# The end of a decoder layer: the last tile but one is finished by three engines, and a few transfers and small steps are moved

### What is the reference?

```python
def reference(...):                    # per layer, for the prompts and for the samples
    cond = silu(c) @ w_ada + b_ada     # -> shift, scale, gate
    h = x * (1 + scale) + shift
    z = h @ w_in                       # 1024 -> 3328: q, k, v, g of attention and of retention
    o_a = sink_attention(q_a, k_a, v_a)            # window 128, learned sinks
    o_r, S = retention_chunks(rotary(q_r), rotary(k_r) * 128 ** -0.5, v_r)
    mixed = concat([o_a * silu(g_a), group_norm(o_r) * gn_w * silu(g_r)])
    y = mixed @ w_out
    r = alpha * x + gate * y
    return (r - mean(r)) * rsqrt(var(r) + 1e-5) * ln_w + ln_b, caches, states
```

### What was edited?

- In the last slot (`U - 1`) ScalarE multiplies `x` of unit `U - 2` by alpha, and GpSimd adds it to that unit's rows. In the step behind it ScalarE takes the mean and the sum of squares of these rows by two passes with `accum_out`, in place of scaling them.
- `finish_last` gates both halves of the last unit, adds, takes the moments, and ends the LayerNorm of units `U - 2` and `U - 1` on VectorE. Rows of the last unit are in `rB`. Both units are stored in halves.
- The loads of the value cache, four in slot 9, are two each in slots 10 and 11.
- In the sample unit the store of unit 14's rows is issued behind the state store of step 9, no longer ahead of the first one; GpSimd waits for VectorE's clamp of the cache scores before it adds the rotation of unit 17.
- ScalarE scales unit 1's rows behind the first exponential of slot 4, and GpSimd takes unit 1's power after the two row operations of unit 0.
- The modulation of group 6 is taken in slots 17 (chunks 0 to 2) and 18 (3 to 7), no longer 18 alone.

```diff
             return sld[:, 2 * u - 4:2 * u - 2, :].rearrange("p a b -> p (a b)")
-        return ot[:, u % 2, :]
+        return rB[:] if u == U - 1 else ot[:, u % 2, :]
 
...
     TORDER = [(0, c) for c in range(5)] + [(1, c) for c in range(5)] + [gc for u in sorted(TSLOT) for gc in TSLOT[u]]
-    HSLOT = {0: [(1, 0, 2), (1, 2, 4), (1, 4, 6), (1, 6, 8)], 4: [(2, 0, 4)], 5: [(2, 4, 8)], 7: [(3, 0, 4)], 8: [(3, 4, 8)], 15: [(5, 0, 5), (5, 5, 8)], 18: [(6, 0, 5), (6, 5, 8)],
+    HSLOT = {0: [(1, 0, 2), (1, 2, 4), (1, 4, 6), (1, 6, 8)], 4: [(2, 0, 4)], 5: [(2, 4, 8)], 7: [(3, 0, 4)], 8: [(3, 4, 8)], 15: [(5, 0, 5), (5, 5, 8)], 17: [(6, 0, 3)], 18: [(6, 3, 8)],
              20: [(7, 0, 4)], 21: [(7, 4, 8)], 24: [(8, 0, 4)], 25: [(8, 4, 8)]}
...
 
+        def row_sums_by_scalar(u):
+            e.wait_ge(p_res, 2)
+            e.wait_ge(p_qk, U)
+            e.wait_ge(a_shl, at(u - 2))
+            e.activation(out=rA[:], in_=o_rows(u), func=AF.Identity, scale=-1.0 / 1024, accum_out=ngm[u % 2]).then_inc(a_mom, 1)
+            e.wait_ge(a_mom, 1)
+            e.activation(out=rA[:], in_=o_rows(u), func=AF.Square, bias=ngm[u % 2], accum_out=ssq).then_inc(a_mom, 1)
+
         def fold_group_weight(k):
...
             evacuate_va(u + 1)
-            scale_out(1)
 
...
                 e.activation(out=Eb[:, 0, :], in_=banks(4), func=AF.Exp, scale=0.125).then_inc(a_Ec, 1)
+                if u == EARLY:
+                    scale_out(1)
                 if u == EARLY + 1:
...
                 if u == U - 1:
+                    e.wait_ge(d_x[(u - 1) % 2], 16 * ((u - 1) // 2 + 1))
+                    e.activation(out=xt[:, (u - 1) % 2, :], in_=xt[:, (u - 1) % 2, :], func=AF.Copy, scale=ALPHA).then_inc(a_xs, 1)
                     scale_out(u - 2)
...
                 evacuate_mixT(u - 1, 1)
-                scale_out(u - 2)
+                row_sums_by_scalar(u - 2)
 
...
 
-        def finish_last(u):
+        def rows_moments_other(u):
+            e.wait_ge(a_mom, 2)
+            e.wait_ge(p_rsl, u - 1)
+            e.tensor_scalar(vpl[u % 2], ssq, 1.0 / 1024, LN_EPS, ALU.mult, ALU.add).then_inc(v_vpl, 1)
+
+        def rows_scale(u):
             o = o_rows(u)
-            e.wait_ge(d_x[u % 2], 16 * (u // 2 + 1))
-            e.wait_ge(d_y[u % 2], y_before(u))
+            step(e.scalar_tensor_tensor(o, o, ngm[u % 2], lnw_bc[:], ALU.add, ALU.mult))
+
+        def rows_finish(u, done):
+            o = o_rows(u)
+            e.wait_ge(p_rsl, at(u))
+            after_steps()
             for nh in range(2):
                 c = slice(nh * 512, (nh + 1) * 512)
-                e.wait_ge(t_y, at(u) + nh)
-                step(e.tensor_tensor(o[:, c], bank(nh), gbc[:, c], ALU.mult))
-                after_steps()
-                step(e.scalar_tensor_tensor(o[:, c], xt[:, u % 2, c], ALPHA, o[:, c], ALU.mult, ALU.add))
-                after_steps()
-                step(e.bn_stats(st_ln[:, nh * 6:(nh + 1) * 6], o[:, c]))
+                e.scalar_tensor_tensor(o[:, c], o[:, c], rsl[u % 2], lnb_bc[:, c], ALU.mult, ALU.add).then_inc(done, 1)
+
+        def gate_half(u, nh):
+            c = slice(nh * 512, (nh + 1) * 512)
+            e.wait_ge(t_y, at(u) + nh)
+            step(e.tensor_tensor(o_rows(u)[:, c], bank(nh), gbc[:, c], ALU.mult))
+
+        def add_half(u, nh):
+            o = o_rows(u)
+            c = slice(nh * 512, (nh + 1) * 512)
+            after_steps()
+            step(e.scalar_tensor_tensor(o[:, c], xt[:, u % 2, c], ALPHA, o[:, c], ALU.mult, ALU.add))
+
+        def sum_half(u, nh):
+            after_steps()
+            step(e.bn_stats(st_ln[:, nh * 6:(nh + 1) * 6], o_rows(u)[:, nh * 512:(nh + 1) * 512]))
+
+        def finish_last(u):
+            e.wait_ge(d_x[u % 2], 16 * (u // 2 + 1))
+            e.wait_ge(p_qk, U)
+            gate_half(u, 0)
+            gate_half(u, 1)
+            add_half(u, 0)
+            add_half(u, 1)
+            sum_half(u, 0)
+            rows_moments_other(u - 1)
+            sum_half(u, 1)
             after_steps()
...
             e.tensor_scalar(vpl[u % 2], mv_ln[:, 1:2], LN_EPS, None, ALU.add).then_inc(v_vpl, 1)
-            step(e.scalar_tensor_tensor(o, o, mv_ln[:, 0:1], lnw_bc[:], ALU.subtract, ALU.mult))
+            e.wait_ge(a_shl, u - 1)
+            step(e.tensor_scalar(ngm[u % 2], mv_ln[:, 0:1], -1.0, None, ALU.mult))
             after_steps()
-            e.wait_ge(p_rsl, at(u))
-            for nh in range(2):
-                c = slice(nh * 512, (nh + 1) * 512)
-                e.scalar_tensor_tensor(o[:, c], o[:, c], rsl[u % 2], lnb_bc[:, c], ALU.mult, ALU.add).then_inc(v_last, 1)
+            rows_scale(u - 1)
+            rows_scale(u)
+            rows_finish(u - 1, v_rows)
+            rows_finish(u, v_last)
 
...
                     gate_out(u - 1)
-                    residual(u - 1)
-                    row_stats(u - 1)
                     update_state(u)
...
 
+        def add_residual(u):
+            o = o_rows(u)
+            e.wait_ge(a_xs, 1)
+            for nh in range(2):
+                c = slice(nh * 512, (nh + 1) * 512)
+                e.wait_ge(v_gy if nh else v_gy0, at(u))
+                e.tensor_tensor(o[:, c], o[:, c], xt[:, u % 2, c], ALU.add).then_inc(p_res, 1)
+
         def row_rstd(u):
...
                 decay_keys(u + 1)
-                row_rstd(1)
                 e.wait_ge(v_lnr, EARLY - 2)
                 affine_bias(0)
+                row_rstd(1)
             elif u in (EARLY, EARLY + 1):
...
                 affine_bias(u - 2)
+                e.wait_ge(v_Ecc, 1)
                 rotate_add(u + 1)
...
                 bias_rows(u - 2)
+                if u == U - 1:
+                    add_residual(u - 1)
                 row_rstd(u - 1)
             elif u == U:
-                affine_bias(u - 2)
                 row_rstd(u - 1)
...
                 e.dma_start(out=kTc, in_=ckT).then_inc(d_kc, 16)
+            if u in (10, 11):
                 e.wait_ge(p_ones, 2)
-                for j in range(4):
+                for j in range(2 * u - 20, 2 * u - 18):
                     e.dma_start(out=va1c[:, 4 * j:4 * j + 4, :, 0:64],
...
                     e.dma_start(out=yp[1, (NT - 1) * 128:NT * 128, nh * 512:(nh + 1) * 512],
-                                in_=ot[:, (U - 1) % 2, nh * 512:(nh + 1) * 512]).then_inc(d_y[(U - 1) % 2], 16)
+                                in_=o_rows(U - 1)[:, nh * 512:(nh + 1) * 512]).then_inc(d_y[(U - 1) % 2], 16)
             elif u == EARLY:
                 store_y(0)
-            elif u == SM or u >= U - 1:
+            elif u == U - 1:
                 store_y(u - 2)
+            elif u == U:
+                for nh in range(2):
+                    e.wait_ge(v_rows, nh + 1)
+                    e.dma_start(out=yp[1, (NT - 2) * 128:(NT - 1) * 128, nh * 512:(nh + 1) * 512],
+                                in_=ot[:, (U - 2) % 2, nh * 512:(nh + 1) * 512]).then_inc(d_y[(U - 2) % 2], 16)
             if live and u != SM and u < U - 1:
...
                     if it == 2 + 16 - NSL:
+                        store_y(u - 2)
                         load_x(u + 1)
```

More of the change, by code:

```diff
@@ L192, in build_program @@
     mv_ln = scr[:, 72:74]
+    ssq = scr[:, 86:87]
     vpl = [scr[:, 78:79], scr[:, 79:80]]
@@ L343, in build_program @@
     (a_ct, a_wo, a_esink, a_hT, a_T, a_kf, a_vf, a_vr, a_va, a_tg, a_Ec, a_Ep, a_Sbf, a_mixR, a_mixT, a_qkrT, a_on,
-     a_En, a_Ecc, a_Sbs, a_oT, a_uT, a_shl, a_m0, a_th) = sems(
+     a_En, a_Ecc, a_Sbs, a_oT, a_uT, a_shl, a_m0, a_th, a_xs, a_mom) = sems(
         "a_ct a_wo a_esink a_hT a_T a_kf a_vf a_vr a_va a_tg a_Ec a_Ep a_Sbf a_mixR a_mixT a_qkrT a_on "
-        "a_En a_Ecc a_Sbs a_oT a_uT a_shl a_m0 a_th")
+        "a_En a_Ecc a_Sbs a_oT a_uT a_shl a_m0 a_th a_xs a_mom")
     (v_scT, v_scG, v_cond, v_g0, v_gS, v_gnwf, v_hTs, v_P, v_gy0, v_gy, v_lnr, v_Ec, v_Ep, v_S, v_vpe, v_rot, v_gc, v_mixA, v_vpl,
-     v_sg, v_lnc, v_En, v_Ecc, v_Snw, v_last, v_step, v_m0, v_rq, v_sh, v_xs) = sems(
+     v_sg, v_lnc, v_En, v_Ecc, v_Snw, v_last, v_step, v_m0, v_rq, v_sh, v_xs, v_rows) = sems(
         "v_scT v_scG v_cond v_g0 v_gS v_gnwf v_hTs v_P v_gy0 v_gy v_lnr v_Ec v_Ep v_S v_vpe v_rot v_gc v_mixA v_vpl "
-        "v_sg v_lnc v_En v_Ecc v_Snw v_last v_step v_m0 v_rq v_sh v_xs")
-    p_ones, p_qk, p_ks, p_rstd, p_rsl, p_vm4, p_lnw, p_yout, p_rq = sems("p_ones p_qk p_ks p_rstd p_rsl p_vm4 p_lnw p_yout p_rq")
+        "v_sg v_lnc v_En v_Ecc v_Snw v_last v_step v_m0 v_rq v_sh v_xs v_rows")
+    p_ones, p_qk, p_ks, p_rstd, p_rsl, p_vm4, p_lnw, p_yout, p_rq, p_res = sems("p_ones p_qk p_ks p_rstd p_rsl p_vm4 p_lnw p_yout p_rq p_res")
     def pe_program(e):
@@ L1804, in sp_program @@
         e.wait_ge(d_y[0], 16 * 17)
-        e.wait_ge(d_y[1], 16 * 15)
+        e.wait_ge(d_y[1], 16 * 16)
     with nc.Block() as block:
```

### What does the profiler show before the change?

One profiled execution on the slowest core, in us unless ns is written; L12 is line 12 of the kernel. 1 busy time (PEld: TensorE's weight loads), 2 busy tenths in 40 slices (PEclk: granted clock), 3 DMA queues, 4 the chain that ended last, 5 costly groups with the idle time before them and its releaser, 6 DMA issues.

```text
span 672.5 us, 14104 instructions; the slowest of 8 cores (664.5 to 672.5 us)
## 1 busy us (share of the span) xinstructions
PE 600.3 (89%) x4180; PEld 304.5 (45%) x4180; DVE 513.5 (76%) x1428; ACT 340.7 (51%) x559; POOL 348.8 (52%) x228
## 2 busy tenths in 40 slices
PE   0049999999999997999999799999999999999981
PEld 0024455445454553555554345454545555555540
DVE  1011888589978978999977589876977897789997
ACT  0023267366556742455585447575555664455540
POOL 4010351256576665556666056654655565466774
PEclk9999999999999998999999899999999999999996
DMA  8999999882583349236547955832553322222232
GB/s 133 210 187 175 210 196 223 185 255 80 137 247 101 118 113 102 68 92 211 183 112 255 316 153 124 227 96 88 171 143 101 87 87 88 87 87 87 80 87 110
DMA packets 68546, 97.68 MB, mean 145 GB/s; under 512 B 44056, under 2 KB 50392, under 8 KB 66040
## 3 DMA queue, kind: packets, MB, share of 16 engines
q1 hardware_dynamic: 61480, 81.58, 43.4%
q0 software_dynamic: 6992, 15.21, 14.9%
HBM read 79.99 MB, written 24.38 MB: 155 GB/s over the span
## 4 chain that ended last, share of the span: by engine, by line
PE 77%; DMA 9%; DVE 6%; issue 3%; POOL 2%; ACT 2%; POOLq 0%; DVEq 0%; another core or an unknown queue 0%; SPq 0%; ACTq 0%
PE ps L365 37%; PE ps L431 14%; PE ps L386 10%; DMA wsb_q<-w_q 6%; PE ps L408 4%; PE ps L464 3%; PE ps L416 2%; PE ps L497 1%; DVE Eb L1236 1%; DMA srs<-sld 1%; PE ps L500 1%; PE ps L454 1%; DMA xT_s<-srT 1%; PE ps L677 1%; PE ps L696 1%
## 5 line engine op out<-in xcount | busy, mean ns | idle before, releaser
L431 PE MATMUL ps<-wog,mixT 128*128 128x512 bf16 x512 | 115.7, 379 | 1.1 <-DMA mixT<-mixed 1.1
L1483 POOL TENSOR_TENSOR ot<-ot,lnb_bc 128x1024 f32<-128x1024 f32 x30 | 70.9, 2364 | 42.3 <-DVE ot L1191 40.3
L1499 POOL TENSOR_TENSOR scr<-scr,smalls_s 128x4 f32<-128x4 f32 x33 | 33.8, 1024 | 102.3 <-DVE scr L1158 88.4
L1505 POOL TENSOR_TENSOR qkr<-rA,rB 128x1024 bf16<-128x1024 f32 x29 | 74.2, 2557 | 16.1 <-DVE rB L1137 11.4
L431 PEld LDWEIGHTS ps<-wog,mixT 128*128 128x128 bf16 x512 | 49.9, 98 | 61.0 <-issue 1.2
L1478 POOL TENSOR_TENSOR ot<-ot,lnw_bc 128x1024 f32<-128x1024 f32 x30 | 70.9, 2362 | 1.9 <-ACT ot L888 1.9
L1493 POOL TENSOR_TENSOR scr<-scr,smalls_s 128x1 f32<-128x1 f32 x33 | 28.4, 861 | 77.2 <-DVE scr L1207 77.2
L386 PE MATMUL ps<-hT,wsb_q 128*128 128x512 bf16 x224 | 56.4, 401 | 2.0 <-DMA wsb_q<-w_q 2.0
L365 PE MATMUL ps<-wsb_vr,hT 128*128 128x512 bf16 x232 | 56.3, 387 | 0.8 <-DVE Sst L1317 0.8
L365 PE MATMUL ps<-wsb_qr,hT 128*128 128x512 bf16 x232 | 55.1, 380 | 0.0
L365 PE MATMUL ps<-wsb_kr,hT 128*128 128x512 bf16 x232 | 54.8, 379 | 0.0
(11 more groups left out here) (205 smaller groups left out, 1201.7 us busy)
## 6 DMA issues: line engine op xcount, KB each, us to landing
xT_s<-xT SPq DMA_DIRECT2D x8, 2048.0 KB, 12.1
xt<-xp SPq DMA_DIRECT2D x32, 512.0 KB, 4.7
yp<-ot SPq DMA_DIRECT2D x29, 512.0 KB, 3.1
tabt<-tabs SPq DMA_DIRECT2D x29, 128.0 KB, 4.4
wog<-wada POOLq DMA_DIRECT2D x3, 1024.0 KB, 24.8
sld<-wada POOLq DMA_DIRECT2D x2, 1024.0 KB, 43.3
sld<-srT SPq DMA_DIRECT2D x8, 256.0 KB, 4.7
xT_s<-srT SPq DMA_DIRECT2D x8, 256.0 KB, 6.5
```

What stands on the lines that cost most here:

```text
L431: ins = e.matmul(bank(bk + nh), mixT[:, u % 2, kc, :], wog[:, kc, nh * 512:(nh + 1) * 512], start=kc == 0, stop=kc == 7)
L1483: e.tensor_tensor(o, o, lnb_bc[:], ALU.add).then_inc(p_yout, 1)
L1499: e.tensor_tensor(rstd, vpe, smalls[:, 16:20], ALU.pow).then_inc(p_rstd, 1)
L1505: e.tensor_tensor(qkr(u).rearrange("p h d -> p (h d)"), rA[:], rB[:], ALU.add).then_inc(p_qk, 1)
```

### How fast was the old version?

| | us |
|---|---|
| time, median of 3 (lowest 675.06, highest 693.96) | 675.54 |
| the profiled execution's own time | 674.07 |
| its span on the slowest core (core 1) | 672.5 |
| PE busy | 600.3 (89%) |
| DVE busy | 513.5 (76%) |
| POOL busy | 348.8 (52%) |
| ACT busy | 340.7 (51%) |
| chain that ended last: PE, DMA, DVE | 77%, 9%, 6% of the span |

### Faster or slower?

The changed kernel takes 665.72 us (median of 4 runs, 665.01 to 668.11), the kernel before 675.37 us (median of 4, 675.06 to 693.96) in the same comparison.

A forecast was written before the change was run, and what follows sets the result against it. The prediction took TensorE to bound the middle and the last two units' LayerNorm on VectorE, GpSimd and ScalarE the last 12 us; 1.5 + 3.3 + 1.7 + 1.0 - 0.5 = 7.0 off 675.5 gave 668.5 us, range 664.5 to 672.5.

The forecast's parts named there:

- slot 10: Middle of the kernel: with two loads per slot, TensorE's 3.6 us wait for VectorE's late clamp goes; gain 3.3 us.
- the sign of slot 17: Group 6's modulation: ScalarE may wait for its transfer ahead of the copy TensorE needs; loss 0.5 us.
- the size of slot 4: Earlier exponential and clamp remove TensorE's 0.8 us wait for the state and a little more; gain 1.0 us.
- The tail: End of the kernel: VectorE's last pass ends at 668.1 in place of 670.0; gain 1.5 us.
- The sample unit: Finished rows' store no longer delays the state stores and loads, on which TensorE waits 2.6 us; gain 1.7 us.
- The slower case: TensorE loses 5 us in slot 17, and slots 10 and 11 each bring a 3.6 us late clamp; near 678 us.

### Why was the prediction right in sign and range, and which of its steps missed?

Forecast were 668.5 us, 7.0 less; measured were 665.7, 9.5 less. The sign, the range and the mechanism in slot 10 held; its size, the sign of slot 17 and the size of slot 4 did not.

**The main cause** is in slot 10, in the middle of the kernel and not at its end. Before, GpSimd issued four cache loads in a row (3.53 us) and so began two passes of 2.36 and 2.33 us late, over VectorE's clamp of the previous block's scores. That clamp, bf16 with both inputs in SBUF, then took 4.75 us in place of 0.68, TensorE stood 3.6 us, and on six of eight cores it went on at half clock. With the loads split two and two, and nothing else changed, the kernel took 670.27 us against 676.19. With the loads left in place, but GpSimd made to wait for the clamp, it took 670.69 against 676.19: the overlap is the cause, not the issuing.

Of such an overlap the Trainium skill (SBUF — State Buffer, "Who interferes with whom") states that a VectorE instruction with two SBUF inputs contends with a GpSimd instruction that reads SBUF. The traces agree: 4.75 us with the overlap, 0.68 us without. The same section states that the order of issue decides who blocks. Against the first pass the trace agrees: it had started at 253.63 and the clamp at 254.09. Against the second it does not: that pass started at 255.95, 1.9 us behind the clamp, and ended at 258.28, and the clamp ended only 0.6 us after it. The measurement decides: the clamp was held up through both passes. Why it did not come between them is not shown.

**The size of slot 10** was the step that missed most. The forecast put the gain at 3.3 us, a little less than TensorE's wait of 3.6, and had no term for the clock; it measured 5.4. The wait costs 3.8 us, read off the two cores that kept the clock. The rest is TensorE's clock behind it: granted 0.50 on core 0 for the next four microseconds, 1.00 on core 3 after the same wait, with slots of 24.95 and 22.43 us. The metric is the slowest core, so the cores that lose the clock set it: with the loads split alone the whole kernel gained 5.9 us, and not 3.8. The Trainium skill (TensorE: Matmul & The Clock Gate, "What's actually happening") names the two levels, 1.2 and 2.4 GHz, and no others; the windows agree, with 0.50 and 1.00 once the level has changed.

**The tail** was put at 1.5 us and measured 1.2 (15.62 to 14.43 us from the last product's first matmul to VectorE's end). The order was forecast rightly: VectorE was to end 10.1 us behind the last matmul and ended 10.8 behind it, with 0.65 spent on waiting for ScalarE's second pass. With the new end alone the kernel took 674.49 against 675.76 us, 1.3 less with an interval of 0.3 to 2.2.

**The sample unit** was put at 1.7 us by the earlier state stores, and measured 1.7 (41.47 to 39.73 us). With the row store put back ahead of them it took 41.66 us, and on the one core that kept TensorE's clock 39.11, against 36.99 to 37.55 on the three such cores of the changed kernel: the cause was right. That the number met is in part luck: with the sample unit unchanged, and only one modulation elsewhere put back, its median was 40.72 us. It depends on how many cores lose that clock: the five others of the changed kernel took 39.25 to 41.14 us. That GpSimd also waits for a clamp there was left out of the sum; with that wait alone taken away seven cores kept the clock and the kernel was faster still, 664.04 us.

**Slot 4** was put at 1.0 us, TensorE's 0.8 us wait for the state and a little more, and measured 1.6, on all cores alike. In the trace two delays went together. Timelines of the kernel before, core 1, and of the changed kernel, core 7, in both of which the slot's gate product starts at 140.4:

```profile
142.85 1.53 DVE L1236 TENSOR_TENSOR Eb<-Eb,lims_s 128x1024 bf16<-128x1024 bf16 x1 [1.23 <-ACT Eb L1013]
144.31 0.86 DVE L1317 SCALAR_TENSOR_TENSOR Sst<-Sst,ps 128x128 f32<-128x128 f32 x4
```

```profile
141.49 0.69 DVE L1248 TENSOR_TENSOR Eb<-Eb,lims_s 128x1024 bf16<-128x1024 bf16 x1
...
142.09 0.88 DVE L1360 SCALAR_TENSOR_TENSOR Sst<-Sst,ps 128x128 f32<-128x128 f32 x4
```

ScalarE's row pass no longer stands ahead of the exponential, so the clamp starts 1.4 us earlier, and the clamp falls between GpSimd's passes and takes 0.69 in place of 1.53 us. By both the state is updated 2.2 us earlier. No run undid this part alone, so how the 1.6 us divide between the two stays open.

**Slot 17** was the step with the wrong sign: it was to lose 0.5 us, as ScalarE would wait there for a transfer. The change gained 0.7 net in slots 18 and 19. In the timeline of the changed kernel, core 7:

```profile
393.49 2.23 ACT L830 ACTIVATE hT<-xT_s,condT 128x512 bf16<-128x512 f32 x3 [2.08 <-PE ps L498]
395.75 1.01 ACT L868 COPY qkrT<-ps 128x1024 bf16<-128x1024 bf16 x1
```

The wait that was forecast is there: ScalarE stands 2.08 us and begins the three chunks at 393.49, when the transfer, issued at 385.01, has just landed (8.2 us). But on this core it ends them as TensorE's transposes end, and the copy starts without delay. On core 5 the transfer lands 9.5 us after its issue and the copy starts 1.2 us after the transposes, and the slot still takes no longer: 14.54 to 14.67 us over the cores, 14.54 before. So the wait cost nothing. The gain is in slot 18, where the gates' tanh no longer stands behind the last three chunks. Timeline of the kernel before, core 1:

```profile
419.15 2.23 ACT L829 ACTIVATE hT<-xT_s,condT 128x512 bf16<-128x512 f32 x3
...
422.53 1.22 DVE L1143 SCALAR_TENSOR_TENSOR sg<-tg,ps 128x1024 bf16<-128x1024 f32 x1 [0.84 <-ACT tg L872]
```

VectorE stood 0.84 us for that tanh before; with the whole modulation back in slot 18 the slot took 16.11 us again, against 15.20.

**The slower case** that the forecast named, a 5 us wait in slot 17 and a late clamp in each of slots 10 and 11, adds up to about 680 us from its own terms, not 678: 668.5, 4.5 for slot 17 (0.5 was counted already) and 7.2 for two clamps. None of it came: slot 10 takes 18.67 us and slot 11 17.7, as before.

### What carries over to other kernels?

Look in the timeline for a single instruction that takes several times its usual duration: here one of 64 clamps took 4.75 us where the mean is 0.82, and it was worth more than the rebuilt end of the kernel. When one engine is late, ask what its late passes will lie over, and price a stall of TensorE with the clock it resumes at, core by core, not with the wait alone. Before you compare medians of a stretch over the cores, split the cores by granted clock: in the sample unit that alone is 2 to 4 us. And a wait that moves a pass off one instruction moves it onto another: check which.

### What did the runs show of the hardware that was not expected?

- A clamp of VectorE that had started 1.9 us before GpSimd's second pass still ended behind it: it took 4.75 us, where a single GpSimd pass made the cache clamp take 2.41 us and without one it took 0.69.
- A wait of TensorE of the same 3.6 us halved the granted clock on six cores and not on the two others; the slots were 24.0 to 24.95 and 22.43 us.
- In the sample unit the granted clock fell on five of eight cores of the changed kernel and on one of eight without GpSimd's wait for the clamp. The unit took 36.93 to 38.19 us on the ten cores that kept the clock in these two kernels and 39.25 to 41.40 on the six that did not.
- Two additions on half rows by GpSimd, the residual's sum without its scaling, took 2.50 us; VectorE took 1.21 us for scaling and sum of the full rows, and 2.02 with a GpSimd pass beside it.
